# Score blocks of banded attention: the order of two 64-row and two 128-row products

### Which function is being tuned?

```python
scores = jnp.einsum('bnqkgd,bnskd->bnkgqs', qb, kb) * (hd ** -0.5)     # hd = 64, 8 heads in 2 groups
...
logits = scores - slopes[None, None, :, :, None, None] * dist[None, :, None, None].astype(jnp.float32)
logits = jnp.where(valid[None, :, None, None], logits, -jnp.inf)
...
p = jnp.exp(logits - mx[..., None])
den = jnp.sum(p, axis=-1) + jnp.exp(sink_l - mx)
```

### What was edited?

The order of four products.

The loop over the two groups is split. First come the two 64-row score products, then the two 128-row bias products; each bank still gets its score product first (`start=True`) and its bias product second.

```diff
                 for g in range(2):
                     rows = slice(64 * g, 64 * g + 64)
                     pe.matmul(b[:, g, :].rearrange("p (h q) -> p h q", h=4), lhsT=kaT[rows, e * 128:(e + 1) * 128],
                               rhs=qa_ring[u % 2][rows, :, cs], start=True, stop=False)
+                for g in range(2):
                     ins = pe.matmul(b[:, g, :].rearrange("p (h q) -> p h q", h=4), lhsT=ident_b, rhs=EB[:, kb, 4 * g:4 * g + 4, :],
                                     start=False, stop=True)
                 ins.then_inc(s_mm["sc"], 1)
```

### What did one profiled run look like?

One profiled execution on the slowest core, in us unless ns is written; L12 is line 12 of the kernel. 1 busy time (PEld: TensorE's weight loads), 2 busy tenths in 40 slices (PEclk: granted clock), 3 DMA queues, 4 the chain that ended last, 5 costly groups with the idle time before them and its releaser, 6 DMA issues.

```text
span 1325.0 us, 26739 instructions; the slowest of 8 cores (1308.3 to 1325.0 us)
## 1 busy us (share of the span) xinstructions
PE 1105.7 (83%) x9319; PEld 816.1 (62%) x9376; DVE 637.2 (48%) x1241; ACT 575.6 (43%) x1147; POOL 430.0 (32%) x434
## 2 busy tenths in 40 slices
PE   0349888898988798897648778799999999999996
PEld 0238767787655455454445555577686868778683
DVE  3348767887563445445656757432222323223231
ACT  2367656676555464555445655322121312212120
POOL 1616756876532200100124445022231212223102
PEclk9979989999999899898879999999999999999999
DMA  9875885441599766623587876401010100101000
GB/s 295 222 235 176 207 218 181 153 169 64 123 145 151 113 143 114 138 62 108 153 277 246 279 258 197 204 4 64 1 65 1 64 33 33 65 1 64 1 33 32
DMA packets 47266, 168.78 MB, mean 127 GB/s; under 512 B 5280, under 2 KB 13088, under 8 KB 44192
## 3 DMA queue, kind: packets, MB, share of 16 engines
q1 hardware_dynamic: 40656, 126.81, 28.7%
q0 software_dynamic: 4752, 24.53, 13.1%
q10 hardware_dynamic: 1728, 15.73, 3.6%
HBM read 162.06 MB, written 46.82 MB: 158 GB/s over the span
## 4 chain that ended last, share of the span: by engine, by line
PE 61%; DMA 11%; issue 9%; DVE 8%; ACT 6%; POOL 3%; SPq 1%; ACTq 0%; DVEq 0%; POOLq 0%
PE psum L929 23%; PE psum L951 11%; PE psum L626 6%; DMA x<-xp 4%; PE psum L879 3%; PE psum L606 2%; PE psum L714 2%; DVE cv L1377 2%; PE psum L701 2%; PE psum L609 2%; DMA m_t<-m 2%; DMA qT_s<-qT_own 2%; POOL xs L1786 2%; PE psum L745 1%; ACT cv L1054 1%
## 5 line engine op out<-in xcount | busy, mean ns | idle before, releaser
L929 PE MATMUL psum<-hfT,Wfi 128*128 128x256 bf16 x2816 | 311.2, 273 | 3.1 <-DVE hfT L1690 3.1
L929 PEld LDWEIGHTS psum<-hfT,Wfi 128*128 128x128 bf16 x2816 | 274.9, 98 | 36.8 <-issue 3.8
L1726 DVE TENSOR_TENSOR gu<-psum,sg 128x256 bf16<-128x256 f32 x176 | 73.9, 423 | 208.1 <-ACT sg L1289 206.2
L1289 ACT ACTIVATE sg<-psum 128x256 f32<-128x256 f32 x176 | 66.4, 382 | 238.5 <-PE psum L929 238.1
L1786 POOL TENSOR_SCALAR xs<-x,st 128x1024 f16<-128x1024 f32 x55 | 161.7, 2941 | 9.7 <-POOL st L1780 9.7
L951 PE MATMUL psum<-Wfo,gu 128*128 128x512 bf16 x688 | 151.1, 379 | 0.8
L626 PE MATMUL psum<-hT,Wk 128*128 128x258 bf16 x1024 | 129.9, 282 | 9.2 <-DVE cv L1380 6.8
L951 PEld LDWEIGHTS psum<-Wfo,gu 128*128 128x128 bf16 x704 | 68.9, 98 | 81.3
L626 PEld LDWEIGHTS psum<-hT,Wk 128*128 128x128 bf16 x1024 | 100.8, 101 | 25.5 <-issue 10.0
L592 PE MATMUL psum<-ident_h,xs 128*128 128x128 f16 x512 | 42.5, 231 | 75.3 <-POOL xs L1786 53.1
L1937 POOL TENSOR_TENSOR xb<-tt,xb 128x1024 f32<-128x1024 f32 x12 | 28.2, 2348 | 226.5 <-DVE tt L1749 226.5
(11 more groups left out here) (245 smaller groups left out, 1843.2 us busy)
## 6 DMA issues: line engine op xcount, KB each, us to landing
x<-xp SPq DMA_DIRECT2D x67, 512.0 KB, 5.4
wm<-w_mod SPq DMA_DIRECT2D x32, 512.0 KB, 4.9
wfi_s<-w_fi POOLq DMA_DIRECT2D x16, 704.0 KB, 17.9
Wfi<-wfi_s ACTq DMA_DIRECT2D x8, 1408.0 KB, 9.5
xb<-xp SPq DMA_DIRECT2D x16, 512.0 KB, 5.0
out<-oo SPq DMA_DIRECT2D x16, 512.0 KB, 2.9
x_s<-xb SPq DMA_DIRECT2D x13, 512.0 KB, 5.7
Wfo<-wfo_s SPq DMA_DIRECT2D x2, 2816.0 KB, 14.9
```

The source lines that it names most:

```text
L929: ins = pe.matmul(banks[m % 4][:, half * 256:(half + 1) * 256], lhsT=Wfi[kc][:, c0:c0 + 128], rhs=hfT_ring[gi % 2][:, kc, :], start=(kc == ...
L1726: dve.tensor_tensor(out=gu[f], in0=banks[m % 4][:, 256:512], in1=sg_ring[m % 3], op=ALU.mult).then_inc(s_gu, 1)
```

### What were the times without the change?

| | |
|---|---|
| three timed runs | 1327.04, 1333.87, 1335.98 us; median 1333.87 us |
| profiled execution, slowest core | span 1325.0 us (the cores 1308.3 to 1325.0 us) |
| PE, matmuls | 1105.7 us busy, 83% of the span, 9319 instructions |
| PEld, weight loads | 816.1 us, 62% |
| DVE / ACT / POOL | 637.2 (48%) / 575.6 (43%) / 430.0 us (32%) |
| score products L745, x96 | 37.9 us busy, 394 ns mean |
| exponential L1107 | 46.8 us busy, 1022 ns mean |
| PE from 500 to 560 us | 49.78 of 60 us busy, granted clock 0.91 |

### What happened to the run time?

Faster: a run takes 0.9% less time than it did.

The kernel takes 1319.18 us after the change, against 1330.2 us before: 11.0 us less (ratio 0.991, 95% interval 0.9883 to 0.9937). The profiled execution has a span of 1311.7 us on its slowest core, core 1; before it was 1325.0 us on core 0.

What follows compares the result with a forecast made beforehand. TensorE was taken as busiest but not always the bound, the chain of waits also passing through the convolutions' exchange and a 22.58 us transfer. 0.36 us a block, 17 us over 48, 65% counted: 1334 - 11 = 1323 us, range 1311 to 1334.

Steps and rivals of the forecast that it cites:

- weight loads come into the open: In each score block, three changes between 64 and 128 rows each seemed to cost 0.10 us; one would remain inside.
- the second score product would stream beside the first: Score pair in separate row halves and banks: second starts at about 0.05 us; if only its load hides, 0.22 us.
- The saving of a block: Score blocks, 390 to 655 us: 0.36 us each, 17 us over 48; without side-by-side streaming 0.19 us, 9 us in all.
- The share that would reach the end: About half of the blocks' time, 31 of 57 us, lies on the chain; 65% of 17 us taken, 11 us.
- the 8.4 us ahead of score products: PE's wait for VectorE ahead of score products, only 8.4 us; taken as reason that rather more than half should count.
- The 1323 us: Forecast time of the whole kernel, 1334 - 11 us; faster by over 1% 0.35, within 1% 0.61.
- The way named to a slower time: Denser TensorE work costs granted clock: twelve blocks lose 10.6 us, 1344 us with no gain; slower by over 1% 0.04.

### Why was the prediction right, and which of its terms were off?

The kernel became 11.6 us faster, by the medians of 1330.2 and 1318.6 us. The main cause is that a score block takes 0.77 us of TensorE from its first product to the next work's, in place of 1.19, by two parts of nearly equal size. With both score products put into the same row half, in the new order, the kernel took 1324.8 us against 1330.8, so that the fewer changes of row count alone bring 6.0 us; the two products side by side, 0.39 us for the pair, bring the other 5.6. The intervals are some 3 us to either side; by the busy time of the blocks the parts are 9.4 and 10.9 us.

- That weight loads come into the open where 64 rows follow 128 or 128 follow 64 was foreseen at 0.10 us each. It held: with all four products over 128 rows in the old order, starts stood 0.22 us apart in place of 0.32 and the kernel took 1318.8 us.
- That the second score product would stream beside the first, 0.05 us later, held and more: the pair's products and their weight loads start 3 to 4 ns apart in the median block. The Trainium skill, in "TensorE: Matmul & The Clock Gate", section "The mechanism", shows products in different row groups, there of 32 rows, that overlap, with starts about 4 ns apart. The trace agrees with it, for two groups of 64 rows.
- The saving of a block was under-sized. 0.36 us were forecast, 17 us in all; the fourth product had started 0.96 us after the first and now starts 0.55 us after it (medians; 0.32 to the first bias product, 0.23 to the second), which is 0.41 us. The forecast had taken the pair 0.05 us too long. Over 48 blocks 0.41 us are 19.7 us, and the busy time of the score blocks fell by 20.3 us, from 66.3 to 46.0 (mean of the cores).
- The share that would reach the end was taken as 65%, from the blocks' share of the chain of waits. By the time it was 11.6 of 20.3 us, 57%, and it was made in another way than the prediction had it. Between the first and the last score product, 264.2 us before and 251.8 after, TensorE's idle time rose by 12.8 us, from 39.1 to 51.9; 9.9 us of that are waits for the release of a convolution's PSUM banks, which comes with VectorE's last operation on them, 24.9 to 34.8. The forecast counted of those waits only the 8.4 us ahead of score products and did not let them grow; about half of the growth, 8.8 to 13.8 us, stands ahead of the convolutions' own products. Against this, the time at 1.2 GHz fell from 42.4 to 29.2 us, and the other matmuls of the stretch took 159.6 us in place of 164.8. So 20.3 - 12.8 + 5.2 = 12.7 us, and the stretch fell by 12.4. Thus a gain of 11 us was forecast and 11.6 us came, with three terms that offset one another: a saving taken too small, waits taken as constant, and a gain of clock that was not foreseen. That the number came so close is in part luck. The 1323 us stand some 4 us above the measured time since the kernel before was taken at 1334 us, from three runs; over eight it is 1330.2.
- The way named to a slower time, more work at the low clock, went the other way: 13.2 us less of it on the mean and less on every core. What brought the clock up was not tried; it also shows with four products over 128 rows (23.9 us at 1.2 GHz), and it does not show between the two orders when two VectorE operations of each convolution, its second and third tap, are shortened (18.9 and 17.9 us). There the new order is 6.9 us faster than the old one, so that by estimate some 5 us of the 11.6 hang on the clock.
- Why the waits came back is settled in part. Between a convolution's products and the release of its banks stand 4.4 us of ScalarE and VectorE, which the change leaves nearly alone (4.5); score blocks fill that time, and shorter ones would fill less. With the two taps shortened, which leaves 3.7 us, the old order took 1308.3 us and the new one 1301.4, and the waits still grew by 8.2 us. With the VectorE product that finishes the convolution before moved behind the release as well, which leaves 2.4 us in the old order and 2.9 us in the new, they grew by 2.2 us, which fits. But TensorE's idle time then grew by 16.7 us. VectorE waited longer for the store of qT_own, the only buffer for a segment's finished q (7.2 us in the old order, 17.4 in the new), and held TensorE; ahead of a score product alone this was 8.6 us. The times were 1305.5 and 1307.8 us, where the kernel before took 1340.2 in the same set of runs: no difference that the runs can tell. So behind the wait for the release stands a second limit, the store. On every core its second instance in the stretch met four or five loads of FFN weights there, against two in the kernels before and after; whether these held it up was not tried. Whether a second qT_own buffer with an early release would let all 20 us through was not tried. The Trainium skill, in "TensorEngine Tiling (Array Packing)", section "PSUM Bottleneck", says that tiling speeds up TensorE and not what empties PSUM, which may then become the limit. For the waits for the release the trace agrees, with 24.9 us before and 34.8 us after; the store is a limit of another kind.

### What carries over to other kernels?

Put two products of 64 rows in different row halves and different banks next to each other: here the pair took 0.39 us, a single one 0.37 us, and each change between 64 and 128 rows cost 0.10 us more. Count these changes: two of them less to a block brought 6.0 us, about as much as the streaming side by side with 5.6. Then ask what TensorE will wait for once it is faster: of 20.3 us saved in the blocks 12.8 us came back as idle time, 9.9 of it ahead of bank releases. The rest of the 11.6 us, some 5 us, are other products that took less time, with less of it at 1.2 GHz, which had not been foreseen.

### What did the runs show of the hardware that was not expected?

A faster TensorE in the blocks went with less time at 1.2 GHz, 29.2 us against 42.4, with more idle time of TensorE, 51.9 us against 39.1. With shortened taps it was 17.9 us against 18.9, and with the release made earlier still, by the product moved behind it, it went the other way, 23.9 us against 19.2. In the stretch the clock fell to 1.2 GHz 9 to 12 times on each core before and 6 to 9 times after. Each fall came during or soon after a wait of TensorE, and yet its waits of 1 us or more rose from 19 to 21 or 22 a core. Why fewer falls came with more waits is open.

The store of qT_own has 512 KB. In all runs it landed in 2.6 to 3.8 us when no load of FFN weights was in flight, and in 5.1 to 13.3 us when two were. On one core of the kernel with that product moved and the new order it met five and stood as 32.1 us on the chain of waits, where VectorE waited 18.6 us for it.
